# A convolution module inside a two-block network: shifted layer norm sums among the taps, and layout transfers ahead of weight loads

## The diff under test

Layout transfers are issued one to two items earlier among the weight loads: that of tile 3 ahead of item 9, those of tiles 4 and 5 ahead of item 10, and those of tiles 6 and 7 ahead of item 11. TensorE sums tiles 0, 1, 3, 4 and 5 (`EARLY`) after the taps of tile 5, VectorE takes their mean off these tiles, and off tiles 6, 7 and 2 (`LATE`) as it evacuates or finishes them; squares and sums of the shifted tiles are formed as tiles become ready, and the variance is the mean square minus the squared mean of the shifted values. Taps of tile 2 start only once the last `hp` is there. VectorE evacuates tiles 6 and 7 instead of ScalarE. The first pair of tiles is normalized and split one tile at a time, and the first item of the second projection goes through its four banks one tile at a time. ScalarE and VectorE take their next item at other points of the normalization.

```diff
@@ -38,6 +38,7 @@
 
 
 ON_DVE, ON_PE = (0, 1, 2), (3, 4, 5, 6, 7)
+EARLY, LATE = (0, 1, 3, 4, 5), (6, 7, 2)
 QW = 284
 
 
@@ -415,7 +416,7 @@
         CG = two(G2B[:, 512:1024])
         CQ = eight(ar(4096, 2048))
         BO = G1B
-        LR, LRR = G2B[:, 0:256], G2B[:, 256:512]
+        LR, LRR, LM, LM2 = (G2B[:, 256 * n:256 * n + 256] for n in range(4))
 
 
 
@@ -615,7 +616,7 @@
                 if i == base["conv"] + NR + 2:
                     quiet(BEFORE["conv"])
                     sp.dma_start(BO[0:1, :], I["conv_pw2_b_2"]).then_inc(*convc())
-                fs = {10: (3,), 11: (4, 5), 13: (6, 7)}.get(i - base["conv"], ())
+                fs = {9: (3,), 10: (4, 5), 11: (6, 7)}.get(i - base["conv"], ())
                 if fs:
                     rows_out(*fs)
                 for f in fs:
@@ -709,9 +710,20 @@
                 x.then_inc(*prj("item", i))
                 prj.also("b", use)
 
-            def proj_a(stage, acts, k0, begin, end):
+            def proj_a(stage, acts, k0, begin, end, one_by_one=None):
 
                 i, w = take()
+                if one_by_one is not None and k0 == 0:
+                    for k in range(2):
+                        one_by_one(k)
+                        for q in range(4):
+                            h, m = q % 2, q // 2
+                            c, r = slice(128 * m, 128 * m + 128), slice(512 * h, 512 * h + 512)
+                            x = mm3(bank[q][:, :], acts[0][:, k0 + k, c], acts[1][:, k0 + k, c], w[0][:, k, r],
+                                    w[1][:, k, r], False, False)
+                    x.then_inc(*prj("item", i))
+                    prj.also("a", stage, k0, begin)
+                    return i
                 for h in range(2):
                     for m in range(2):
                         q = 2 * m + h
@@ -1324,12 +1336,19 @@
                     proj_b(("conv_g", j))
                 place = {f: banks.hold(pe, b, "taps", f) for f, b in ((3, 1), (4, 2), (5, 3))}
                 place[6], place[7] = (banks.next(pe, RING, "taps", f) for f in (6, 7))
-                bs = banks.next(pe, RING, "ln_sum")
-
-                def total(f):
-
-                    pe.wait_ge(*(vec if f in ON_DVE else aps).at("conv_tile", f))
-                    return pe.matmul(bank[bs][:, 0:256], ones, CA[:, f, :], start=f == 0, stop=f == 7, skip_group_check=True)
+                bs, bq = banks.next(pe, RING, "ln_shift"), banks.next(pe, RING, "ln_square")
+
+                def total(f, b, among):
+
+                    pe.wait_ge(*(aps if f in (3, 4, 5) else vec).at("conv_tile", f))
+                    return pe.matmul(bank[b][:, 0:256], ones, CA[:, f, :], start=f == among[0], stop=f == among[-1],
+                                     skip_group_check=True)
+
+                def square(f):
+
+                    pe.wait_ge(*act.at("ln_square", f))
+                    return pe.matmul(bank[bq][:, 0:256], ones, CQ[:, f, :], start=f == EARLY[0], stop=f == LATE[-1],
+                                     skip_group_check=True)
 
                 def bias(q, idle=0):
 
@@ -1350,27 +1369,26 @@
                             x = pe.matmul(bank[place[f]][32 * j:32 * j + 32, 0:256], d, HQ[f][:, j, 4 * m:4 * m + 256],
                                           start=m == 0, stop=m == 7)
                     x.then_inc(*mm("tile_taps", f))
+                    if f == 5:
+                        for e in EARLY:
+                            x = total(e, bs, EARLY)
+                        x.then_inc(*mm("ln_shift"))
                     if f == 6:
-                        total(0)
-                        total(1)
-                        total(3)
-                for f in (4, 5, 2, 6, 7):
-                    x = total(f)
-                x.then_inc(*mm("ln_sum"))
+                        for e in EARLY:
+                            square(e)
+                bs = banks.next(pe, RING, "ln_sum")
+                for f in LATE:
+                    total(f, bs, LATE).then_inc(*mm("ln_sum", f))
+                    x = square(f)
+                x.then_inc(*mm("ln_square"))
                 pe.wait_ge(*convc.all(1))
-                bias(0)
-                bias(2)
-                b = banks.next(pe, RING, "ln_square")
+                for q in (0, 2, 1):
+                    bias(q)
+                bias(3, idle=5)
                 for q in range(4):
-                    pe.wait_ge(*act.at("ln_square", q))
-                    for f in (2 * q, 2 * q + 1):
-                        x = pe.matmul(bank[b][:, 0:256], ones, CQ[:, f, :], start=f == 0, stop=f == 7)
-                x.then_inc(*mm("ln_square"))
-                bias(1)
-                bias(3, idle=14)
-                for q in range(4):
-                    pe.wait_ge(*vlo.at("conv_y", q))
-                    proj_a("conv", Y8, 2 * q, False, q == 3)
+                    if q:
+                        pe.wait_ge(*vlo.at("conv_y", q))
+                    proj_a("conv", Y8, 2 * q, False, q == 3, lambda k: pe.wait_ge(*vlo.at("conv_y", k, "first")))
 
             def stick():
                 group, late_group = RING[:3], RING[:2]
@@ -1950,17 +1968,25 @@
                                   bias=prm("conv_dw_b_2", f)).then_inc(*aps("conv_tile", f))
                     banks.free(("taps", f), aps)
 
-                for f in ON_PE:
+                ac.activation(SM[:, 1:2], eps, ACT.Sqrt)
+                for f in (3, 4, 5):
                     with_bias(f)
-                for q in range(4):
-                    s = slice(2 * q, 2 * q + 2)
-                    ac.wait_ge(*vec.at("centred", q))
-                    ac.activation(CQ[:, s, :], CA[:, s, :], ACT.Square).then_inc(*act("ln_square", q))
-                ac.wait_ge(*mm.at("ln_square"))
-                b = banks.of("ln_square")
-                ac.activation(LRR, bank[b][:, 0:256], ACT.Sqrt, bias=eps, scale=1.0 / D).then_inc(*aps("ln_square"))
-                banks.free(("ln_square",), aps)
-                for q in range(4):
+                for f in EARLY:
+                    ac.wait_ge(*vec.at("shifted", f))
+                    ac.activation(CQ[:, f, :], CA[:, f, :], ACT.Square).then_inc(*act("ln_square", f))
+                for f in LATE:
+                    ac.wait_ge(*vec.at("conv_tile", f))
+                    ac.activation(CQ[:, f, :], CA[:, f, :], ACT.Square).then_inc(*act("ln_square", f))
+                ac.wait_ge(*vec.at("ln_variance"))
+                ac.activation(LRR, LRR, ACT.Sqrt, bias=eps).then_inc(*act("ln_root"))
+                for f in range(2):
+                    ac.wait_ge(*vec.at("ln", 0, f))
+                    ac.activation(CQ[:, f, :], CA[:, f, :], ACT.Silu, scale=prm("conv_ln_w_2", f),
+                                  bias=prm("conv_ln_b_2", f)).then_inc(*act("conv_y", 0, f))
+                    ac.wait_ge(*act.last())
+                    ac.copy(Y8[0][:, f, :], CQ[:, f, :]).then_inc(*ahi("conv_y", 0, f))
+                take()
+                for q in range(1, 4):
                     s = slice(2 * q, 2 * q + 2)
                     ac.wait_ge(*vec.at("ln", q))
                     for f in (2 * q, 2 * q + 1):
@@ -2773,14 +2799,14 @@
                 own(ve.memset(HP[:, :, 0:30], 0.0))
                 own(ve.memset(HP[:, :, 286:288], 0.0))
 
+                done, newest = dict.fromkeys(ON_DVE, 0), {}
+
                 def dve_taps():
 
-                    done = dict.fromkeys(ON_DVE, 0)
-                    newest = {}
                     while True:
                         for f in ON_DVE:
                             w = done[f]
-                            if w == 31 or f // 2 > state["conv"]:
+                            if w == 31 or f == 2 and state["conv"] < 3:
                                 continue
                             if w == 0:
                                 x = ve.tensor_scalar(CA[:, f, :], HP[:, f, 0:256], prm("conv_dw_w_2", f),
@@ -2792,11 +2818,27 @@
                             x.then_inc(*vec())
                             newest[f] = vec.last()
                             done[f] += 1
-                            if w == 30:
+                            if w == 30 and f < 2:
                                 vec.also("conv_tile", f)
                         if min(done.values()) == 31:
                             return
                         yield
+
+                def more(n):
+                    for _ in range(n):
+                        next(steps, None)
+
+                def shift(f):
+
+                    ve.tensor_tensor(CA[:, f, :], CA[:, f, :], LR, SUB).then_inc(*vec("shifted", f))
+
+                def evacuated(f):
+
+                    b = banks.of("taps", f)
+                    ve.wait_ge(*mm.at("tile_taps", f))
+                    ve.scalar_tensor_tensor(CA[:, f, :], bank[b][:, 0:256], prm("conv_dw_b_2", f), LR, ADD, SUB).then_inc(
+                        *vec("conv_tile", f))
+                    banks.free(("taps", f), vec)
 
```

(57 more changed lines are left out.)

## The program it belongs to

```python
def conformer_conv_mixer(xn, pw1_w, pw1_b, dw_w, dw_b, ln_w, ln_b, pw2_w, pw2_b):
    h = xn @ pw1_w + pw1_b                     # 1024 -> 2048
    a, gate = jnp.split(h, 2, axis=-1)
    h = a * jax.nn.sigmoid(gate)
    h = lax.conv_general_dilated(              # 31 taps, causal, one filter per channel
        h, dw_w[:, None, :].astype(h.dtype), window_strides=(1,),
        padding=[(CONV_WIDTH - 1, 0)], dimension_numbers=('NWC', 'WIO', 'NWC'),
        feature_group_count=D_MODEL) + dw_b
    h = layer_norm(h, ln_w, ln_b)              # over the 1024 channels, population variance
    h = jax.nn.silu(h).astype(xn.dtype)
    return h @ pw2_w + pw2_b
```

## Where the time went without the edit

| What | Value |
|---|---|
| Median of 3 runs | 1937.94 us |
| The profiled execution | 1934.09 us, span 1932.5 us |
| TensorE matmul busy | 1879.7 us (97%) |
| VectorE busy, ScalarE busy | 1313.7 us (68%), 1027.9 us (53%) |
| Chain that ended last | PE 87%, DVE 7%, ACT 3%, DMA 1% |
| Last matmul of the first projection starts | 978.64 us |
| Taps on TensorE (L1350) | 981.14 to 1004.2 us |
| Sum matmuls of the layer norm (L1332), 16 passes | the first at 999.0 us, the last at 1006.1 us |
| Reciprocal on VectorE (L2829) | 1014.42 us, 1.75 us long |
| First matmul of the second projection (L647) | 1019.46 us |

### One profiled run, no edit

The page is one execution under the profiler, slowest core; times in us unless marked ns, Lnnn a source line. Parts: engine busy times, 40 slices in busy tenths (PEclk is TensorE's granted clock), DMA queues, the critical chain, the costliest instruction groups (busy, mean ns, idle before and its releaser), DMA issues.

```text
span 1932.5 us, 26732 instructions
## 1 busy us (share of the span) xinstructions
PE 1879.7 (97%) x11060; PEld 1608.9 (83%) x11060; DVE 1313.7 (68%) x1659; ACT 1027.9 (53%) x1243; POOL 5.0 (0%) x7
## 2 busy tenths in 40 slices
PE   9899999999999999999999999998999999999998
PEld 7688897788888888888968888896888898888886
DVE  3877778788885567765876666666666684667664
ACT  3437766767764555444426444565544554655442
POOL 0000000000000000000000000000000000000000
PEclk9999999999999999999999999999999999999999
DMA  8952226999945345656453555542455555346552
GB/s 315 340 186 66 66 76 226 362 317 313 310 150 193 132 153 164 206 185 206 138 159 128 200 195 178 192 137 88 153 196 196 175 196 195 133 132 195 199 193 76
DMA packets 232115, 358.47 MB, mean 185 GB/s; under 512 B 8090, under 2 KB 180027, under 8 KB 231740
## 3 DMA queue, kind: packets, MB, share of 16 engines
q1 hardware_dynamic: 231266, 356.50, 54.9%
q10 hardware_dynamic: 730, 0.27, 0.1%
HBM read 354.96 MB, written 1.79 MB: 185 GB/s over the span
## 4 chain that ended last, share of the span: by engine, by line
PE 87%; DVE 7%; ACT 3%; issue 1%; DMA 1%; SPq 0%; POOL 0%; ACTq 0%; DVEq 0%
PE bank L647 13%; PE bank L648 13%; PE bank L649 13%; PE bank L702 12%; PE bank L707 6%; PE bank L684 6%; PE bank L686 6%; PE bank L685 6%; DVE wlo L2070 2%; PE bank L943 1%; ACT whi L1505 1%; DVE ARENA L2790 1%; PE bank L1070 1%; PE bank L764 1%; PE bank L920 1%
## 5 line engine op out<-in xcount | busy, mean ns | idle before, releaser
L2070 DVE TENSOR_TENSOR wlo<-raw,whi 128x2048 fp32r<-128x2048 f32 x282 | 644.7, 2292 | 183.3 <-ACT whi L1505 181.7
L1505 ACT CAST whi<-raw 128x2048 fp32r<-128x2048 f32 x282 | 536.5, 1908 | 163.1 <-PE bank L649 114.1
L647 PE MATMUL bank<-whi,YH 128*128 128x512 f32 x816 | 322.0, 395 | 6.5 <-DVE YL L2594 4.3
L648 PE MATMUL bank<-wlo,YH 128*128 128x512 f32 x816 | 319.7, 392 | 0.0
L649 PE MATMUL bank<-whi,YL 128*128 128x512 f32 x816 | 319.2, 391 | 0.0
L684 PE MATMUL bank<-HH,whi 128*128 128x256 f32 (+1 forms) x928 | 283.5, 306 | 1.3 <-POOL HL L2976 0.9
L686 PE MATMUL bank<-HH,wlo 128*128 128x256 f32 (+1 forms) x928 | 276.2, 298 | 0.0
L685 PE MATMUL bank<-HL,whi 128*128 128x256 f32 (+1 forms) x928 | 276.1, 297 | 0.0
L702 PE MATMUL bank<-HH,whi 128*128 128x512 f32 x1024 | 245.2, 390 | 2.4 <-DVE HH L2176 1.9
L702 PEld LDWEIGHTS bank<-HH,whi 128*128 128x128 f32 x1024 | 191.0, 188 | 44.6 <-DVE HH L2176 4.2
L647 PEld LDWEIGHTS bank<-whi,YH 128*128 128x128 f32 x816 | 154.4, 189 | 39.6 <-DVE YL L2594 6.4
(11 more groups left out here) (405 smaller groups left out, 2072.4 us busy)
## 6 DMA issues: line engine op xcount, KB each, us to landing
raw<-in_ffn_w SPq DMA_DIRECT2D x128, 1024.0 KB, 5.4
raw<-in_ret_w_in SPq DMA_DIRECT2D x48, 1024.0 KB, 5.3
ARENA<-in_w_mod SPq DMA_DIRECT2D x23, 1024.0 KB, 8.7
raw<-in_hg_w_in SPq DMA_DIRECT2D x20, 1024.0 KB, 8.4
raw<-in_ret_w_out SPq DMA_DIRECT2D x16, 1024.0 KB, 4.9
raw<-in_moe_w_gate SPq DMA_DIRECT2D x26, 512.0 KB, 5.1
raw<-in_moe_w_up SPq DMA_DIRECT2D x26, 512.0 KB, 6.3
raw<-in_moe_w_down SPq DMA_DIRECT2D x12, 1024.0 KB, 7.8
```

Source lines behind the costliest of these rows:

```text
L647: pe.matmul(ps, lh, rh, start=start, stop=False)
L648: pe.matmul(ps, lh, rl, start=False, stop=False)
L1505: ac.copy(whi[i % NS][:, :], raw[place[i]][:, :]).then_inc(*whi_("w", i))
L2070: ve.tensor_tensor(wlo[i % NS][:, :], raw[place[i]][:, :], f32(whi[i % NS][:, :]), SUB).then_inc(*wlv("w", i))
```

## Timing with the edit

About level: a run takes 0.13% more time than it did.

The changed kernel takes 1939.54 us (median of 20 runs, 1935.68 to 1942.01), the kernel before 1936.69 us (20 runs, 1934.05 to 1939.13). The ratio is 1.0013, with a 95% interval of 1.0007 to 1.0019: about 2.5 us slower (2.85 us between the medians), and clear of noise. The two profiled executions took 1941.24 and 1934.09 us. Of that difference 4.48 us are already there at the last matmul of the convolution's first projection (983.12 against 978.64 us), and they are there before any changed work: the store of tile 3, the first transfer that was moved, starts at 962.25 against 957.77 us.

A forecast was written before the change was run, and what follows sets the result against it. The prediction took VectorE's taps and the serial layer norm, not TensorE, to bound the kernel from 979 to 1019 us. Its sum was 1937.9 - 3 + 5.5 + 2.4 = about 1943 us, range 1938.0 to 1946.5.

The forecast's parts named there:

- the case that had been given 0.28: Whole kernel: the time stays within 0.2% of the kernel before; chance 0.28.
- item 10 behind the layout of tiles 4 and 5: At the entry: the weight load lands near 982 to 984 us, delaying cast, last gate and taps; loss taken as 5.5 us.
- The gain of the shifted sums: Last tap to first low half: 14.8 us becomes about 7, about 5 is lost before the last tap; net gain about 3.
- the forecast shifts, evacuations and lonely dependent taps of tile 2: On VectorE before the last tap: some ten small operations, and tile 2's dependent taps running alone, cost about 5 us.
- The loss behind the first low half: Second projection: VectorE takes an item and scales all pairs before the second low half; TensorE waits about 2.4 us.
- The forecast wait: TensorE, done with the first item in 5.5 us, waits about 2.4 us for the second pair's low half.
- -3 + 5.5 + 2.4: Shifted sums gain 3 us, late item 10 costs 5.5, waiting at the second pair costs 2.4; added to 1937.9 us.

## Looking back

### Why the prediction was right on the time and its direction, and wrong on one step

**Outcome.** Forecast were 1943.0 us (1938.0 to 1946.5) against 1937.9 us before, with slower by over 0.2% as the likeliest case at 0.62. Measured were 1939.54 against 1936.69 us, a ratio of 1.0013 (1.0007 to 1.0019). The range held and the direction was right, but the slowdown stayed below 0.2%, the case that had been given 0.28: about 5 us were forecast, 2.5 to 2.9 us came. The main cause of the loss is that one 1 MB weight load (item 10) was issued behind the layout transfers of tiles 4 and 5, which started the last sigmoid gate 5.1 us later. Below, the stage is the time from the start of the last matmul of the first projection to the first addition of the result to X, and the low half of a tile or pair is the rest that VectorE forms when it splits the normalized activations.

**The main cause: item 10 behind the layout of tiles 4 and 5. Right.** Program order on SyncE's queue made the weight item 10 wait for a store that needs the third pair of tiles. The forecast was that its load goes out near 976 us and the last gate starts 4 to 6.5 us later. In the trace the load went out 3.85 us ahead of the last projection matmul instead of 12.0 us (974.8 us on the scale of the kernel before), its cast waited 10.08 us for it, and the gate started 5.44 us behind that matmul instead of 0.31 us: 5.1 us later. The kernel before with nothing but the new order of transfers had the gate 5.15 us behind the matmul, its stage 63.70 us instead of 58.83 us, and took 1940.6 us, a ratio of 1.0012 (1.0003 to 1.0021). The changed kernel with the old order of all transfers took 0.9998 of the time before, and with item 10 put back ahead of tiles 4 and 5, but tile 3 left ahead of item 9, it took 0.9999; both had the gate 0.32 us behind the matmul. So the loss is shown from both sides. That ScalarE's program holds the cast of a weight item needed much later ahead of the gate needed now is what carried a late load onto the path.

**The gain of the shifted sums, about 3 us. Right.** From the last gate to the end of the first low half it is 40.45 us before and 37.44 us after; with the gate on time it was 37.04 and 37.03 us, a gain of 3.4 us. Behind the last tap 6.5 us are left of 14.8 us. Ahead of its end 5.5 us are lost, 30.49 us from the gate instead of 24.96; besides the forecast shifts, evacuations and lonely dependent taps of tile 2, there is a wait of 1.60 us for the early sums, which the prediction did not name.

**The loss behind the first low half: 2.4 us forecast, 2.95 us measured, and the mechanism was wrong.** The step that failed is that VectorE's order (a weight item and all the scaling ahead of the second pair's low half) makes TensorE wait at the second item. In the changed kernel TensorE never waits there: the second low half is ready at 1033.86 us, and TensorE comes to the second item only at 1034.58 us. Instead TensorE itself was late and slow. It started the projection 1.43 us behind the first low half instead of 0.06, and the 24 matmuls of the first item took 7.15 us instead of 5.57, seven of them starting 0.42 us or more apart; the two differences, 1.37 and 1.58 us, are the whole 2.95 us. That the forecast size came near is luck.

The bias and idle matmuls now follow the last sums with little time left. The first six bias matmuls ran at the full clock, the ten idle ones and the last two biases mostly at the low one, until 1027.43 us. With the old order of transfers it was worse: 1.84 us late, thirteen slow matmuls, 22.62 us from low half to X against 18.07 us before. There, forming the second low half 3.1 us earlier left the stage as it was (59.93 against 59.98 us). Leaving out the ten idle matmuls made it 2.14 us shorter, with one trace of each, and the times moved the same way, a ratio of 0.9983 (0.9972 to 0.9994) to the kernel before.

The forecast wait existed, hidden close behind this loss. It appeared in the two runs in which TensorE was on time, at 0.57 us without the idle matmuls and at 0.45 us with three biases moved ahead of the taps of tile 7. An estimate from the rows: in the changed kernel an on-time start and a first item at full clock would have left TensorE waiting 1033.86 - 1026.00 - 0.06 - 5.57 = 2.2 us. The two losses do not add, since the later one sets the time: repairing TensorE alone in the changed kernel would give back about 0.7 us of the 2.95. What the prediction left out is that the old normalization gave TensorE the time to do its biases and to get its clock back.

The clock rests on rows of this case. After, the granted clock was 1.00 from 1004.2 to 1023.4 us, 0.50 from 1024.0 to 1030.0 us, and 1.00 again from 1031 us on; before, it was 0.50 from 1010 to 1012 us, 1.00 again from 1014 us, and stayed so to 1042 us, over the projection's start at 1019.46 us. These are the two levels, 1.2 and 2.4 GHz. Ahead of the fall after, TensorE had waited 1.53 us for the evacuation of tile 7, and ran eight short sums and then six matmuls on one row of weights. The Trainium skill, on the page "TensorE: Matmul & The Clock Gate", section "Wait — 56ns, not 53.3ns?", gives 426.7 ns between starts of back-to-back matmuls of 512 columns at the low level and 215.7 ns at the high one; the trace agrees on the low one (0.43 us) and shows 0.23 us, somewhat more, for the high one.

**The sum.** -3 + 5.5 + 2.4 was 4.9 us; the stage grew by 5.07 us (5.13 - 3.01 + 2.95). The whole kernel grew by 0.13%, 2.5 us with an interval of 1.4 to 3.7 us. Of the 3.5 us between the forecast 1943.0 us and the measured 1939.54 us, 1.25 us are the starting value, 1937.94 us from 3 runs against 1936.69 us from 20. The order alone shows the same gap, 4.9 us in its trace and 0.6 to 4.1 us in its times. One piece of it is visible in the two traces: in the stick-breaking stage, which was not changed, the offset between them falls from 9.55 us to 7.31 us (the same table loads stand at 1309.39 and 1318.94 us, then at 1365.40 and 1372.71 us), where the clock before was 0.73 over 12 us (from 1308 us) and after 1.00 over the same work. But with the order alone the remainder from the addition to X to the end was 894.26 us against 895.03 us before, so most was not returned there. Each kernel has one trace; the remainders of all eight lie between 892.86 and 895.45 us, and the last matmul of the first projection between 978.33 and 983.21 us, so single executions differ by as much as the effect. Why the times show less than the stage is not settled.

### What to carry to other kernels

In a queue that issues in program order, ask of each transfer moved ahead of another what it waits for: here a layout store that needs a late result held back a 1 MB load by over 8 us, and an engine that had to cast that load ahead of urgent work passed the delay on. Shortening a serial chain on one engine also takes the time in which another engine did its small chores; check that the consumer is ready, and at what clock, when the chain ends. Idle matmuls that fill a wait are work like any other: here, with the wait gone, they kept TensorE busy past the moment it was needed and ran mostly at the low clock themselves, and without them the stage was 2.14 us shorter.

### What the runs showed of the hardware that was not expected

The small stores of tiles are quick on an empty queue and slow behind weights. In the stretch from 980 to 1000 us before, the store of tiles 6 and 7, issued behind two weight loads, took 9.1 us to land, and in the stretch from 984 to 1003 us after, with nothing ahead, 1.8 us (the summaries of transfers there: KB each, median us to landing; before first):

```profile
hp_rows<-ARENA SPq DMA_DIRECT2D x2, 144.0 KB, 9.1
```

```profile
hp_rows<-ARENA SPq DMA_DIRECT2D x2, 144.0 KB, 1.8
```

The Trainium skill says, in "DMA: Bandwidth & Descriptors", section "Queues, rings and completion order", that each DMA engine consumes the descriptors of a ring in their order; the two rows agree with it. The quicker transfers were worth nothing on the time. In the kernel before with only the new order the way from the last gate to the first low half was 40.44 us against 40.45; and in the changed kernel with the old order, where the layouts come late, TensorE waited 2.36 us for VectorE's taps ahead of the early sums, and not for a layout.

The low clock lasted for 7 matmuls of the second projection (starts 0.42 us or more apart) in the changed kernel, 13 with the old order of transfers, 12 with only item 10 put back ahead of tiles 4 and 5, 13 with the second low half formed earlier, and 7 without the idle matmuls. And adding matmuls did not keep the clock up: with three biases ahead of the taps of tile 7 the granted clock was 1.00 over the biases and 0.50 from 1009 to 1011 us over the taps behind them, which took 5.35 us instead of 3.66 us.
